# Two plain pairs of units instead of three at the head of each feed-forward stage, with VectorE's sums reordered

**Profile.** One profiled execution on the slowest core, in us unless ns is written; L12 is line 12 of the kernel. 1 busy time (PEld: TensorE's weight loads), 2 busy tenths in 40 slices (PEclk: granted clock), 3 DMA queues, 4 the chain that ended last, 5 costly groups with the idle time before them and its releaser, 6 DMA issues.

```text
span 2883.8 us, 51493 instructions
## 1 busy us (share of the span) xinstructions
PE 2721.9 (94%) x20303; PEld 2501.7 (87%) x20303; DVE 1765.9 (61%) x2923; ACT 1066.2 (37%) x1898; POOL 211.3 (7%) x310
## 2 busy tenths in 40 slices
PE   7999999999999899999998999999978867999999
PEld 7999998787878599999987899999955545999999
DVE  6848753636363678486533684875568844684783
ACT  5525432222222255254314452543235522452451
POOL 0000003212121000000002000000010022000000
PEclk9999999999999999999999999999979988999999
DMA  3232232424242322222316323242140055223222
GB/s 119 85 105 89 89 116 73 143 99 146 94 138 101 118 92 92 90 97 83 125 68 223 103 84 100 88 142 91 51 157 2 1 166 163 96 88 103 78 86 90
DMA packets 84121, 293.70 MB, mean 102 GB/s; under 512 B 10658, under 2 KB 18948, under 8 KB 82898
## 3 DMA queue, kind: packets, MB, share of 16 engines
q1 hardware_dynamic: 64224, 212.37, 22.1%
q0 software_dynamic: 19696, 78.56, 7.8%
HBM read 265.01 MB, written 34.26 MB: 104 GB/s over the span
## 4 chain that ended last, share of the span: by engine, by line
PE 83%; DVE 8%; issue 3%; DMA 2%; ACT 2%; POOL 1%; POOLq 1%; ACTq 0%; DVEq 0%
PE ps L565 38%; PE ps L688 10%; PE ps L690 10%; PE ps L692 10%; PE ps L1178 4%; PE ps L1799 2%; DVE att_stats L2307 1%; DVE probs L2319 1%; PE ps L1775 1%; PE ps L2209 1%; PE ps L1229 1%; DVE w_low L445 1%; DVE probs_T L2329 1%; DMA sample_state<-in_state 1%; DMA out_state_s<-sample_state 1%
## 5 line engine op out<-in xcount | busy, mean ns | idle before, releaser
L445 DVE TENSOR_TENSOR w_low<-w_staged,w_high 128x1024 fp32r<-128x1024 f32 (+1 forms) x182 | 257.3, 1414 | 372.0 <-ACT w_high L440 361.9
L440 ACT ACTIVATE w_high<-w_staged 128x1024 fp32r<-128x1024 f32 (+1 forms) x182 | 212.8, 1169 | 733.5 <-PE ps L565 586.1
L565 PE MATMUL ps<-hh_s,w_high 128*128 128x288 f32 x1408 | 300.6, 295 | 5.6 <-DVE w_low L445 5.6
L565 PE MATMUL ps<-hl_s,w_high 128*128 128x288 f32 x1408 | 300.8, 294 | 0.0
L565 PE MATMUL ps<-hh_s,w_low 128*128 128x288 f32 x1408 | 298.7, 293 | 0.0
L688 PE MATMUL ps<-xh_s,w_high 128*128 128x288 f32 x912 | 270.1, 296 | 1.9 <-issue 1.9
L688 PE MATMUL ps<-t_high,w_high 128*128 128x288 f32 x912 | 268.9, 295 | 1.0 <-DVE w_low L857 1.0
L690 PE MATMUL ps<-xl_s,w_high 128*128 128x288 f32 x912 | 269.2, 295 | 0.0
L690 PE MATMUL ps<-t_low,w_high 128*128 128x288 f32 x912 | 269.1, 295 | 0.0
L692 PE MATMUL ps<-t_high,w_low 128*128 128x288 f32 x912 | 268.6, 295 | 0.0
L692 PE MATMUL ps<-xh_s,w_low 128*128 128x288 f32 x912 | 268.5, 294 | 0.0
(11 more groups left out here) (446 smaller groups left out, 6119.5 us busy)
## 6 DMA issues: line engine op xcount, KB each, us to landing
w_staged<-in_wa SPq DMA_DIRECT2D x190, 512.0 KB, 3.3
w_staged<-in_wb SPq DMA_DIRECT2D x64, 704.0 KB, 4.1
w_next_pair<-in_wa SPq DMA_DIRECT2D x80, 512.0 KB, 3.3
sample_state<-in_state POOLq DMA_DIRECT2D x32, 512.0 KB, 6.8
out_state_s<-sample_state POOLq DMA_DIRECT2D x32, 512.0 KB, 4.6
cmp_pages<-in_pages_cmp POOLq DMA_DIRECT2D x36, 256.0 KB, 4.6
cmp_pages<-in_pages_cmp SPq DMA_DIRECT2D x28, 256.0 KB, 4.7
k_pages<-in_pages_k SPq DMA_DIRECT2D x32, 128.0 KB, 3.2
```

What stands on the lines that cost most here:

```text
L440: act.activation(wh[:, slot, 0:size], wf[:, slot, 0:size], ACT.Copy).then_inc(hi_ready, 1)
L445: dve.tensor_tensor(wl[:, slot, 0:size], wf[:, slot, 0:size], wh[:, slot, 0:size].bitcast(F32), ALU.subtract).then_inc(lo_ready, 1)
L565: mm = pe.matmul(ps[:, out + h, 0:HALF], w[:, slot, cols:cols + P], m[:, h * HALF:(h + 1) * HALF], start=(first and n == 0), stop=(last an ...
```

**Starting point.**

| | us |
|---|---|
| median of 3 runs | 2885.46 |
| lowest to highest | 2883.3 to 2886.49 |
| the profiled execution's own time | 2885.47 |
| its span in the profile | 2883.8 |
| TensorE (PE) busy | 2721.9 (94%), 20303 matmuls |
| VectorE (DVE) busy | 1765.9 (61%) |
| ScalarE (ACT) busy | 1066.2 (37%) |

**Task.**

```python
def rmsnorm(x, g):
    x32 = x.astype(jnp.float32)
    y = x32 * lax.rsqrt(jnp.mean(x32 * x32, axis=-1, keepdims=True) + EPS)
    return (y * g.astype(jnp.float32)).astype(x.dtype)

def swiglu(xn, w_in, w_out):
    a, b = jnp.split(xn @ w_in, 2, axis=-1)
    return (jax.nn.silu(a) * b) @ w_out
...
    for layer in range(DEPTH):
        ...
        x = x + 0.5 * swiglu(rmsnorm(x, ffn_norm[layer, 0]), ffn_w_in[layer, 0], ffn_w_out[layer, 0])
        # x = x + mixer(x): retention in layer 0, sparse attention in layer 1
        x = x + 0.5 * swiglu(rmsnorm(x, ffn_norm[layer, 1]), ffn_w_in[layer, 1], ffn_w_out[layer, 1])
```

**Change tried.** In each of the four stages the first half runs two plain pairs and nine seven-product pairs, where it ran three and eight. The splits, the gate, the silu and the up of the third plain pair go. On VectorE the three later input sums and the four weight sums now stand ahead of `gate(1)`, and `up(1)` stands between the low parts of pieces 6 and 2. What is computed is the same.

```diff
--- before.py
+++ after.py
@@ -62,7 +62,7 @@
 NQ = KT // 2
 UQ = NQ * P
 US = 3 * UQ
-PLAIN = {"ffn0": (3, 0), "ffn1": (3, 0), "ffn2": (3, 0), "ffn3": (3, 0)}
+PLAIN = {"ffn0": (2, 0), "ffn1": (2, 0), "ffn2": (2, 0), "ffn3": (2, 0)}
 RU, RU0, RU1 = 16, 9, 8
 STAGES = ["ffn0", "ret", "ffn1", "kv", "ffn2", "nsa", "ffn3"]
 UNITS = {"ret": RH * RU, "kv": 12, "nsa": 18}
@@ -769,15 +769,12 @@
                         silu(0)
                         split_high(act, ub + 3, 1, UA)
                         silu(1)
-                        split_high(act, ub + 4, 0, UA)
-                        split_high(act, ub + 5, 1, UA)
                         if m == KEPT:
                             act.wait_ge(kv_sent, 16 * 8)
                         sum_high(act, run, 7)
                         sum_high(act, run, 5)
                         piece_high(act, run, 1, 0, o0)
                         piece_high(act, run, 7, 0, o0)
-                        silu(2)
                         sum_high(act, run, 6)
                         piece_high(act, run, 6, 0, o0)
                         piece_high(act, run, 2, 0, o0)
@@ -1068,26 +1065,22 @@
                             up(0)
                         split_low(dve, ub + 3, 1, UA)
                         x_sum(dve, run, 7)
-                        gate(1)
-                        split_low(dve, ub + 4, 0, UA)
                         x_sum(dve, run, 6)
                         x_sum(dve, run, 4)
-                        up(1)
-                        split_low(dve, ub + 5, 1, UA)
-                        half_roots(dve, cv)
                         for p in (7, 5, 6, 3):
                             weight_sum(dve, run, p, 0)
+                        gate(1)
+                        half_roots(dve, cv)
                         if m == KEPT:
                             dve.wait_ge(kv_sent, 16 * 8)
                         sum_low(dve, run, 7)
                         sum_low(dve, run, 5)
                         piece_low(dve, run, 1, 0)
                         piece_low(dve, run, 7, 0)
-                        gate(2)
                         sum_low(dve, run, 6)
                         piece_low(dve, run, 6, 0)
+                        up(1)
                         piece_low(dve, run, 2, 0)
-                        up(2)
                         piece_low(dve, run, 5, 0)
                         sum_low(dve, run, 4)
                     else:
```

**After the run.** Run time stayed within half a per cent, up by 0.35%.

| | before | after |
|---|---|---|
| median | 2884.6 us (6 runs) | 2894.37 us (6 runs) |
| lowest to highest | 2877.5 to 2886.49 us | 2890.31 to 2899.07 us |
| ratio, with 95% interval | | 1.0035 [1.0024, 1.0047] |
| span of the profiled execution | 2883.8 us | 2888.7 us |

The kernel became slower by 0.35%, about 10 us (7 to 14 by the interval).

The account below looks back on a forecast made before the run. TensorE was taken to bound the kernel where the change acts. Stalls of 19 us plus 2 us of slow clock less 6.3 us saved gave nearly +15 us: 2900 us, between 2891 and 2906.

Parts of the forecast that it names:

- The saving: TensorE, all four stages: one pair converted in each saves 48 matmuls at 0.132 us, 6.3 us.
- The chain ahead of the first product: Each stage's head, after the fourth unit's low part: VectorE and ScalarE work of about 12.7 us before the first product.
- six terms: Input sums 4.1, weight sums 2.8, gate(1) 0.8, ScalarE about 1.8, two input low parts 2.7, first piece's low part 0.7 us.
- The stalls: TensorE after unit four: new stalls of about 6.2 us in stages one and three, 3.3 in two and four; 19 in all.
- The clock: TensorE behind the stalls: may run slow for some microseconds; 2 us allowed in all.
- The sum: Whole kernel: stalls 19 us plus clock 2 less saving 6.3, nearly +15 us.
- the whole fits into VectorE's idle time: Stage heads: gate(1) and the seven sums fit VectorE's idle time, no stall, 2879 us; no chance of its own given.

Follow-up runs that it names:

- second trace: The kernel before, unchanged, run once more to get another trace of it; 2878.95 us.

**Why the prediction was right.**

The prediction was 2900 us, 15 us slower; measured were 2894.37 us, 10 us slower (0.35%), inside its range of 2891 to 2906. Its mechanism, a new wait ahead of the first seven-product pair, is what the traces show. That its sum lies near the growth in the traces is in part luck, since two of its errors cancel.

**The cause.** The third and fourth units are the last plain work (a pair has two units). With two plain pairs, TensorE finishes the fourth unit before VectorE has the first seven-product pair ready, and it stood idle for 6.1, 3.5, 4.6 and 3.5 us in the four feed-forward stages, 17.7 us in all, where it waited 1.0 us before. Matmuls at the lower clock cost another 7.3 us. Together that outweighs the 48 matmuls saved (6.3 us) and 4.6 us of shorter waits that went. The chain is VectorE's own work between the fourth unit's low part and the first piece's: 12.6 us, of which only 1.5 are idle.

**Step by step.**

- The saving: 48 matmuls at 0.132 us, 6.3 us. The count fell from 20303 to 20255, and at full clock the pace stayed at 0.132 us. Right.
- The chain ahead of the first product: forecast "about 12.7 us", found 12.6 us in each stage. The forecast's six terms add up to 12.9. Its estimate of 1.8 us for ScalarE's silu and first high part was 1.9.
- The stalls: forecast 6.2, 3.3, 6.2 and 3.3 us. Three came within 0.2 us. In the third stage it was 4.6, because the fourth unit ran partly at the low clock there (8.1 us for its 48 matmuls) and ended later; in the run with the input sums on GpSimd, which did not touch that stage and where the unit ran at full clock (6.6 us), the stall was 6.1.
- The clock: the term was too small. 2 us were allowed in all; the slow matmuls of the four stretches cost 7.3 us more than before. In 17 matmuls behind the first stage's stop alone 1.9 us were lost, in 24 behind the second stage's 1.6 us.
- The other waits: the forecast had no term for them. TensorE's time without work grew by 13.1 us, not by 17.7, since 4.6 us of shorter waits of the kernel before were gone: the 1.0 us above, 2.5 us ahead of its first seven-product matmuls, and one of 0.8 us (2.3 in its second trace) ahead of the first stage's fourth unit.
- The sum: forecast 19 + 2 - 6.3, nearly 15; found 17.7 - 4.6 + 7.3 - 6.3, about 14 us in the four stages of the traces (498.8 to 512.8). The clock was 5.3 us dearer than allowed, and the stalls and the waits that went took 5.9 back: that is luck. By the timed medians the loss is 10 us, and 13.6 is the end of the interval. The rest of the program scatters by several microseconds from one execution to the next (its three untouched stages by 11.6 us over eight traces), which may hold the difference; this was not settled further.

**The rivals.** That the whole fits into VectorE's idle time and only the saving is left (2879 us) fell with the stalls. That the reordering causes the loss: with gate(1), VectorE's emptying of the third unit's bank, put back in its old place and two pairs kept, 14.6 us of stall stayed and the kernel took 2891.98 us, as slow as the kernel after within the intervals. The new order with three plain pairs took 2905.63 us, but 10.9 of its 19.9 us of stall are a wait of VectorE for weights that the kernel after does not have. That the high parts waiting behind gate(1) and the silu are the main cause: with the high parts ahead of the silu three stalls shrank by the 1.5 us of that wait, and the four stages by 5.9 us together; the rest stayed. The time did not fall with it (2892.44 us), which is not explained. That the amount of VectorE's work sets it: with the input sums taken off VectorE in the first and fourth stages, the chain went from 12.75 to 8.7 us up to the first product, by the 4.0 us of the sums. The stall fell from 6.1 to 0.25 us and from 3.5 to 0.50, but about 1.8 us of the fall in the first stage came from a fourth unit that ran at the low clock. This shows what the first product waits for; the run was not faster (2897.47 us), because GpSimd slowed VectorE at another place, and TensorE stopped for 5.9 and 2.7 us there. That some order of VectorE's list hides the whole chain was tried once and remains open: the order tried let product 1 start at once and made product 6 wait 6 to 7.5 us behind a ScalarE operation that had been fed too late, and it took 2902.87 us.

**What to carry to other kernels.**

Plain work at the head of a fast phase is also cover for that phase's preparation. Before a piece of it is converted, add up what the preparing engine does between the last thing the plain work needs and the first thing the fast phase needs, and compare it with the plain work that is left; here 12.6 us stood against 6.7 to 9.3. Add what a stop costs behind it: here matmuls at the lower clock cost 7.3 us more than before beside 17.7 us of stall. When a list on one engine is reordered, follow each result through the in-order list of the engine that takes it: a high part whose input was moved to the end of VectorE's list blocked ScalarE's unrelated copy behind it.

**What the runs showed of the hardware.**

- Two-input float32 subtractions of 128 x 1152 on GpSimd took 2.67 us each (5.34 for two), against 1.35 on VectorE. While they ran, VectorE's 128 x 576 product, copy and subtraction took 1.27, 2.78 and 3.05 us instead of 0.76, 0.46 and 0.76: GpSimd's 11 us of work made VectorE lose 5.1 us in the first stage. The Trainium skill, "GPSIMD Engine Reference", section "Key points", says that GpSimd shares its SBUF interfaces with VectorE, with contention where VectorE's instruction has two SBUF inputs or works in a 2-port mode. The trace agrees for the product and the subtraction, which have two inputs; in which mode the copy ran, no view shows. That elementwise work is about twice as fast on VectorE, which the same section says, agrees as well.
- The stops of 3.5 to 6.1 us ahead of the first product were in every stage of the kernel after followed by matmuls at 0.24 us, and so was one of 2.1 us at the norm of the second stage in the kernel before. Stops of 2.0 us ahead of the first product, in the second and fourth stages of the run with the high parts ahead of the silu, were not: 30 matmuls behind each took 4.0 us at a granted clock of 1.00. Behind the 2.7 us ahead of the third stage's fourth unit the clock stayed high in three of the eight traces and fell in five, among them the second trace of before and the one of the kernel after.
